# Moving the weight split to one engine, half-tile norms, and partition-major reads of the expert matrices

**Trace summary.** One profiled execution on the slowest core, in us unless ns is written; L12 is line 12 of the kernel. 1 busy time (PEld: TensorE's weight loads), 2 busy tenths in 40 slices (PEclk: granted clock), 3 DMA queues, 4 the chain that ended last, 5 costly groups with the idle time before them and its releaser, 6 DMA issues.

```text
span 1225.7 us, 14458 instructions
## 1 busy us (share of the span) xinstructions
PE 1135.5 (93%) x5590; PEld 876.2 (71%) x5590; DVE 831.4 (68%) x1130; ACT 651.4 (53%) x875; POOL 373.5 (30%) x181
## 2 busy tenths in 40 slices
PE   5999999999998899998889999999999898999976
PEld 4889976787776566665767999767877665666655
DVE  3728788554945667777895478875557546777777
ACT  4254365564532577776433453746535526777753
POOL 3411111132341144445352110213314411444450
PEclk9999899999999999999899998999999999999988
DMA  7643443332542499996437325342345354999931
GB/s 272 223 158 104 164 147 105 137 137 98 189 172 83 161 320 345 338 337 236 160 113 254 129 71 207 138 137 78 129 149 202 107 172 142 345 342 342 340 137 69
DMA packets 140712, 229.48 MB, mean 187 GB/s; under 512 B 6304, under 2 KB 74272, under 8 KB 140640
## 3 DMA queue, kind: packets, MB, share of 16 engines
q1 hardware_dynamic: 137664, 219.90, 52.3%
q0 software_dynamic: 2688, 7.17, 1.9%
q10 hardware_dynamic: 288, 1.43, 0.3%
HBM read 227.43 MB, written 1.05 MB: 186 GB/s over the span
## 4 chain that ended last, share of the span: by engine, by line
PE 64%; DVE 13%; ACT 9%; POOL 6%; DMA 5%; issue 2%; SPq 0%; DVEq 0%; ACTq 0%; POOLq 0%
PE bank L626 16%; PE bank L627 15%; PE bank L630 15%; POOL weight_lo L1500 6%; ACT weight_hi L1186 5%; DMA ring<-in_exp_w_up 5%; DVE weight_lo L1639 4%; PE bank L699 3%; PE bank L705 3%; PE bank L702 2%; PE bank L760 1%; DVE xtok L1881 1%; PE bank L815 1%; DVE h L1928 1%; DVE h L1930 1%
## 5 line engine op out<-in xcount | busy, mean ns | idle before, releaser
L1186 ACT ACTIVATE weight_hi<-ring 128x1024 fp32r<-128x1024 f32 x384 | 395.0, 1056 | 336.3 <-PE bank L627 235.0
L1639 DVE TENSOR_TENSOR weight_lo<-ring,weight_hi 128x1024 fp32r<-128x1024 f32 x276 | 377.9, 1396 | 205.5 <-ACT weight_hi L1186 202.9
L1500 POOL TENSOR_TENSOR weight_lo<-ring,weight_hi 128x1024 fp32r<-128x1024 f32 x108 | 284.2, 2637 | 692.7 <-ACT weight_hi L1186 692.6
L630 PE MATMUL bank<-weight_lo,hT 128*128 128x512 f32 (+1 forms) x576 | 226.2, 393 | 0.0
L626 PE MATMUL bank<-weight_hi,hT_lo 128*128 128x512 f32 x448 | 184.7, 412 | 13.6 <-DVE hT_lo L1650 9.8
L627 PE MATMUL bank<-weight_hi,hT 128*128 128x512 f32 x448 | 181.3, 405 | 0.0
L630 PEld LDWEIGHTS bank<-weight_lo,hT 128*128 128x128 f32 x576 | 112.1, 195 | 25.9
L626 PEld LDWEIGHTS bank<-weight_hi,hT_lo 128*128 128x128 f32 x448 | 86.7, 194 | 40.2 <-DVE hT_lo L1650 8.7
L626 PE MATMUL bank<-weight_hi,hS_lo 128*96 128x512 f32 x256 | 102.8, 401 | 4.8 <-DVE hS_lo L2032 2.3
L627 PE MATMUL bank<-weight_hi,hS 128*96 128x512 f32 x256 | 101.1, 395 | 0.0
L627 PEld LDWEIGHTS bank<-weight_hi,hT 128*128 128x128 f32 x448 | 86.6, 193 | 19.6
(11 more groups left out here) (288 smaller groups left out, 1928.5 us busy)
## 6 DMA issues: line engine op xcount, KB each, us to landing
ring<-in_w_in SPq DMA_DIRECT2D x68, 1024.0 KB, 7.5
ring<-in_exp_w_gate SPq DMA_DIRECT2D x32, 1024.0 KB, 5.6
ring<-in_exp_w_up SPq DMA_DIRECT2D x32, 1024.0 KB, 8.2
ring<-in_exp_w_down SPq DMA_DIRECT2D x32, 1024.0 KB, 6.5
ring<-in_w_branch SPq DMA_DIRECT2D x24, 1024.0 KB, 6.3
ring<-in_w_out SPq DMA_DIRECT2D x8, 1024.0 KB, 6.2
ring<-in_ple_w_gate SPq DMA_DIRECT2D x8, 1024.0 KB, 6.4
lnp<-in_ln_g POOLq DMA_DIRECT2D x6, 512.0 KB, 6.7
```

The source lines that it names most:

```text
L630: return start, mm(out_, reduced(ah), reduced(bl), start=False, stop=last)
L1186: nc.scalar.activation(reduced(hi), whole, ACT.Copy).then_inc(piece_rounded, 1)
L1500: nc.gpsimd.tensor_tensor(reduced(lo), whole, hi, ALU.subtract).then_inc(remainder_ready["pool"], 1)
L1639: V.tensor_tensor(reduced(lo), whole, hi, ALU.subtract).then_inc(remainder_ready["dve"], 1)
```

**Old kernel.**

| | before |
|---|---|
| median of 3 runs | 1229.43 us (1228.73 to 1230.59) |
| profiled execution, its time / its span | 1227.47 / 1225.7 us |
| busy: PE / DVE / ACT / POOL | 1135.5 / 831.4 / 651.4 / 373.5 us |
| subtractions on DVE (L1639, all units in weight_hi) | 276, mean 1396 ns |
| subtractions on POOL (L1500, the same) | 108, mean 2637 ns |
| 430 to 560 us, DVE: subtractions (L1639) | 63, 83.1 us |
| 430 to 560 us, DVE: all else (L2042, L2050, L2058) | 15.9 us |
| PE idle, waiting for a normalised half (L619 for DVE h L1930) | 17.8 us, 7 times |
| PE idle, waiting for a POOL subtraction (L626 for L1500) | 11.0 us, 25 times |

**Task.**

```python
for i in range(2):
    mix = mixing_sublayer(h, ...)           # w_in projections, SSD, attention, pooling, w_branch, w_out
    h = layer_norm(ALPHA * h + mix, ln1_g[i], ln1_b[i])
    # top-1 of 4 groups, then top-2 of 4 experts in it; 16 experts, each
    #   (silu(h @ w_gate[e]) * (h @ w_up[e]) * weight[e]) @ w_down[e]
    #   w_gate, w_up: 1024 x 256, w_down: 256 x 1024
    h = layer_norm(ALPHA * h + hierarchical_moe(h, ...), ln2_g[i], ln2_b[i])
    ple = (p[i] @ ple_w_proj[i]) * sigmoid(h @ ple_w_gate[i])
    h = layer_norm(ALPHA * h + ple, ln3_g[i], ln3_b[i])
```

**Change tried.** VectorE takes nearly all subtractions; GpSimd keeps piece 3 of q0 and of ple_gate0 and piece 0 of ple_gate1. The units with `hi` buffers of their own are now the first of their pair (q0, out0, ple_gate0). Around the norms the halves of a tile are normalised, transposed and split in turn with pieces of weights. The expert matrices are read so that one partition holds neighbouring rows, `(p k)` in place of `(k p)`: 8 KB of a gate or up matrix in one piece where it was eight rows of 1 KB, and 8 KB of a down matrix where it was two rows of 4 KB. TensorE then takes the columns of h and u with strides, to match. The path for overfull groups, which this data does not take, is changed to suit.

```diff
-SECOND = {("q", 1): "early", ("out", 1): "early", ("ple_gate", 1): "late"}
-RING_UNITS = [u for u in SPLIT_UNITS if u not in SECOND]
+OWN = {("q", 0): "early", ("out", 0): "early", ("ple_gate", 0): "late"}
+RING_UNITS = [u for u in SPLIT_UNITS if u not in OWN]
...
 def remainder_on_pool(unit):
 
-    if unit in (("q", 0), ("out", 0), ("ple_gate", 0)):
-        return (1, 2, 3)
-    if unit in SECOND:
-        return (2, 3)
-    return (3,)
+    return {("q", 0): (3,), ("ple_gate", 0): (3,), ("ple_gate", 1): (0,)}.get(unit, ())
...
                     elif kind == "gu":
                         for i, m in enumerate((w_gate, w_up)):
-                            pairs.append((k8[:, :, i * HID:(i + 1) * HID],
-                                          m[L, n // 4, n % 4].rearrange("(k p) n -> p k n", p=P)))
+                            pairs.append((dst[:, i * 2048:(i + 1) * 2048].rearrange("p (k n) -> p k n", k=KT),
+                                          m[L, n // 4, n % 4].rearrange("(p k) n -> p k n", p=P)))
                     elif kind == "down":
                         for i in range(2):
                             e = n + i
                             pairs.append((dst[:, i * 2048:(i + 1) * 2048].rearrange("p (k n) -> p k n", k=2),
-                                          w_down[L, e // 4, e % 4].rearrange("(k p) n -> p k n", p=P)))
+                                          w_down[L, e // 4, e % 4].rearrange("(p k) n -> p k n", p=P)))
...
-                            last = mm(ps(name)[:, 0:NS], h[:, t, d * P:(d + 1) * P], sel[:, t, :],
+                            last = mm(ps(name)[:, 0:NS], h[:, t, d:D:KT], sel[:, t, :],
                                       start=t == 0, stop=t == 1)
...
-                            last = tr(ps(("uT", e))[:, k * CAP:(k + 1) * CAP], u_s[0:CAP, e % 2, k * P:(k + 1) * P],
+                            last = tr(ps(("uT", e))[:, k * CAP:(k + 1) * CAP], u_s[0:CAP, e % 2, k:HID:2],
                                       ident[0:CAP, 0:CAP])
...
                 more = L + 1 < DEPTH
-                remainders(("ple_gate", 0))
                 residual(("acc", 0, 0), 0, 0)
                 moments(0, residual(("acc", 0, 1), 0, 1))
                 normalised(1, 0)
                 transposed_remainder("hT3", hT, hT_lo, 0)
-                remainders(("ple_gate", 1), (0,))
+                remainders(("ple_gate", 1), (1,))
                 residual(("acc", 1, 0), 1, 0)
                 moments(1, residual(("acc", 1, 1), 1, 1))
-                remainders(("ple_gate", 1), (1,))
-                normalised(1, 1)
-                transposed_remainder("hT3", hT, hT_lo, 1)
+                remainders(("ple_gate", 1), (2,))
+                normalised(1, 1, (0,))
+                remainders(("ple_gate", 1), (3,))
+                normalised(1, 1, (1,))
+                transposed_remainder("hT3", hT, hT_lo, 1, (0,))
                 embedded(0, 0)
+                transposed_remainder("hT3", hT, hT_lo, 1, (1,))
                 moments(0, embedded(0, 1))
...
```

More of the change, by code:

```diff
@@ L228, in job_table @@
     jobs.append(("dense", None))
+    for t in range(TT):
+        for j in range(2):
+            job(("hTd", t, j), 6 + j)
     for e in range(NE):
@@ L233, in job_table @@
             for b in range(NE // 2):
-                job(("comb", b), 4 + b % 4)
-            for b in range(NE):
+                job(("comb", b), 4 + b % 2)
+            for b in range(NE - 4):
                 job(("pad", b), 4 + b % 2)
@@ L517, in piece @@
             whole, lo = (x[:, UNIT_AT[unit] % RING, :].rearrange("p (k n) -> p k n", k=KT) for x in (ring, weight_lo))
-            if unit not in SECOND:
+            if unit not in OWN:
                 hi = weight_hi[:, (RING_PIECE_AT[unit] + i) % HI_RING, :]
-            elif SECOND[unit] == "late":
+            elif OWN[unit] == "late":
                 hi = late_hi[:, i, :]
@@ L523, in piece @@
                 hi = (early_hi0, early_hi1)[i // 2][:, i % 2, :]
+            if unit[0] == "gu":
+                ks = slice(2 * i * HID, 2 * (i + 1) * HID)
+                whole, lo = (x[:, UNIT_AT[unit] % RING, :].rearrange("p (a n) -> p a n", a=2)[:, :, ks]
+                             for x in (ring, weight_lo))
+                return whole, lo, hi.rearrange("p (a n) -> p a n", a=2)
             if unit[0] == "xbc":
@@ L639, in token_piece @@
                             ps((name, t))[:, :], (lhs[0][:, k, cols], lhs[1][:, k, cols]), (hi[:, kk, :], lo[:, kk, :]),
-                            k == 0, k == KT - 1, piece_done=unit not in SECOND and t == TT - 1 and kk == 1)
+                            k == 0, k == KT - 1, piece_done=unit not in OWN and t == TT - 1 and kk == 1)
                         if k == 0 and t == released:
@@ L774, in second_tile @@
                     def second_tile(t, n, i):
-                        if (t, n) == (0, 1) and i in (1, 2):
-                            h_transposed("hT1", 1, 0, (i - 1,))
+                        if (t, n, i) == (0, 1, 1):
+                            h_transposed("hT1", 1, 0, (0,))
+                        if (t, n, i) == (1, 0, 0):
+                            h_transposed("hT1", 1, 0, (1,))
                     tokens_by_tile((("q0", ("q", 0)), ("q1", ("q", 1))), h2, "hT1", second_tile)
@@ L1007, in gate_up_piece @@
                         pe.wait_ge(*split(("gu", e), i, L))
-                        _, lo, hi = piece(("gu", e), i)
+                        _, lo, hi = (x.rearrange("p a (k n) -> p k a n", k=2)
+                                     for x in piece(("gu", e), i))
                         slots = slice(e // MOE_E * CAP, (e // MOE_E + 1) * CAP)
@@ L1106, in _ @@
                 with pe.Else():
+                    for t in range(TT):
+                        for j in range(2):
+                            name = ("hTd", t, j)
+                            pe.wait_ge(*free(name, L))
+                            for i in range(4):
+                                last = tr(ps(name)[:, i * P:(i + 1) * P], h[:, t, 4 * j + i:D:KT], ident)
+                            done(last, name)
+                    pe.wait_ge(*taken(("hTd", 1, 1), L))
                     for e in range(0, NE, 2):
@@ L1122, in _ @@
                             free_acc()
-                            pe.sem_inc(bank_full[4], NE // 2)
-                            pe.sem_inc(bank_full[5], NE // 2)
+                            pe.sem_inc(bank_full[4], NE // 2 - 2)
+                            pe.sem_inc(bank_full[5], NE // 2 - 2)
                         arrived(("down", e))
@@ L1143, in after_gate @@
                 def after_gate(t, n, i):
[L1144 to L1148, removed]
+                    if (t, n) == (0, 1) and i in (1, 3):
+                        h_transposed("hT3", 1, 2, (i // 2,))
+                    if (t, n) == (1, 1) and i in (2, 3) and L + 1 < DEPTH:
+                        h_transposed("hT1", 0, 0, (i - 2,), L + 1)
                 h_transposed("hT3", 0, 2)
@@ L1168, in _, with evict_split @@
             for L in range(DEPTH):
-                def evict_split(name, dst, t, L=L):
-                    for j in range(2):
+                def evict_split(name, dst, t, halves=range(2), L=L):
+                    for j in halves:
                         act.wait_ge(*full((name, t, j), L))
@@ L1344, in _ @@
                 rounding(("branch", 1))
-                rounding(("out", 0), (0, 1, 2))
+                rounding(("out", 0))
+                rounding(("out", 1), (0, 1, 2))
                 evict_split("mT", hT, 0)
-                rounding(("out", 0), (3,))
+                rounding(("out", 1), (3,))
                 evict_split("mT", hT, 1)
-                rounding(("out", 1))
                 def ln_sqrt(i, t):
@@ L1446, in _ @@
                 with act.Else():
+                    for t in range(TT):
+                        for j in range(2):
+                            act.wait_ge(*full(("hTd", t, j), L))
+                            ev(hT_plain[:, 4 * j:4 * j + 4, t * P:(t + 1) * P], ("hTd", t, j), L,
+                               in_=ps(("hTd", t, j)).rearrange("p (a b) -> p a b", a=4))
                     for e in range(NE):
@@ L1459, in _ @@
                     act.sem_inc(piece_rounded, PIECES * len(MOE_UNITS))
+                    act.wait_ge(act_ready, L * NE + NE)
                     rounding(("ple_gate", 0))
@@ L1465, in _ @@
                 more = L + 1 < DEPTH
-                rounding(("ple_gate", 1), (0, 1))
+                rounding(("ple_gate", 1))
                 ln_sqrt(1, 0)
-                rounding(("ple_gate", 1), (2,))
                 evict_split("hT3", hT, 0)
-                rounding(("ple_gate", 1), (3,))
                 ln_sqrt(1, 1)
+                ple_gate(0, 0)
+                if more:
+                    rounding(("q", 0), (0, 1), L + 1)
                 evict_split("hT3", hT, 1)
-                ple_gate(0, 0)
                 ple_gate(0, 1)
```

(71 more changed lines are left out.)

30 lines of the change are left out of this document (7 added, 23 removed).

**After the run.** The edit saved 1.6% of the run time.

The changed kernel took 1209.38 us (median of 4, 1207.54 to 1211.92) against 1230.01 us (median of 4, 1228.73 to 1232.25): a ratio of 0.9835, 95% interval 0.9816 to 0.9853. It is 20.6 us faster. Its profiled execution took 1208.35 us, with a span of 1206.6 us.

What follows compares the result with a forecast made beforehand. Transfers were taken to bound the expert stage at 18.6 us a pair. Gains of 14 us there and 20 us around the norms, together 34 us off 1230.01 us, gave 1195 us, range 1176 to 1214.

Steps and rivals of the forecast that it cites:

- 14 us from the expert stage: Expert stage: a pair falls to 17.7 us, a gain of 0.9 us for each of 16 pairs, 14 us.
- 20 us around the norms: Norms, layer boundary, merge and output projection: less contention with GpSimd quiet and halves interleaved gains 20 us.
- 4 us were forecast for the merge and output projection: Before merge and output projection: of GpSimd waits totalling 11.0 us over the kernel, perhaps 4 us are won.
- 16 us after the experts and at the layer boundary: Norms behind the experts: each layer wins some 6 us after the experts, the layer boundary 4 us.
- I expect 17.7 us a pair: Expert stage: transfers at 15.7 us, PE and DVE at 17.0 us overlap imperfectly, giving 17.7 us a pair.
- reads at 401 GB/s or more: Expert stage: partition-major reads at this rate need 15.7 us a pair, so transfers stop being the limit.
- That the transfers set the pace before: Expert stage before: DMA engines 1.00 busy at 339 GB/s need 18.6 us a pair; PE only about 17.0 us.
- The rival to the other side: Expert stage: DVE becomes the bound at 19.5 us a pair, norms win nothing, kernel 1243 us; slower given 0.06.

**Why the prediction was right in its range and wrong in one of its two terms.**

The forecast was 1195 us, between 1176 and 1214; 1209.4 us were measured. The gain was put at 34 us and came to 20.6. It had two terms: 14 us from the expert stage and 20 us around the norms. One came, the other did not. That the time still fell inside the range is owed to its width of 38 us, not to the working.

- **The main cause of the measured gain: GpSimd's subtractions left the merge and the norms.** With only those before the first norm put back on GpSimd the kernel took 1217.5 us, with only those at the norms after the experts put back 1222.1 us, against 1209.4 us; the kernel before took 1230.0 us. (The second costs more than the change had won there, 11.5 against 10.6 us in the stretches concerned, as q's pieces then slow the next norm's passes too.) Two things were wrong with them there. GpSimd needed 2.3 to 3.4 us for a piece that VectorE does in 1.22 us when it is undisturbed, and it had three of out0 in a row on the chain that PE waited for (8.07 us). And beside them a normalising pass of VectorE took 2.83 us instead of 0.73; it took 3.21 us again when GpSimd's subtractions were put back there.
- **The forecast of 20 us around the norms was nearly right in size.** The stretches there won 6.9 + 6.8 us before the router and 5.0 + 5.6 us after the experts, 24.3 us. The split among them was not: 4 us were forecast for the merge and output projection, where 13.7 us came, and 16 us after the experts and at the layer boundary, where 10.6 us came. The size for the merge was taken from PE's waits that name GpSimd (11.0 us in the whole kernel). In that stretch of one layer only 2.0 us of them do; the chain that ended last there ran for 13.1 us through GpSimd's subtractions, and it is the chain that should have been priced. Some 4 us of the merge's gain stayed when the engine was put back; they go with the new order of the out pieces, which no run undid by itself. And not all of PE's wait at a norm is contention: with GpSimd's piece of each expert unit alone put back, the passes had their usual 0.75 us and PE still waited 4.0 us for a normalised half, as VectorE idled 2.92 us for a square root that stood behind ScalarE's late weight roundings.
- **The step that failed: "I expect 17.7 us a pair", a gain of 14 us in the expert stage.** It rested on reads at 401 GB/s or more freeing the pace for PE and VectorE, both at 17.0 us. A pair of experts takes 18.7 us, and the stage grew by 2.2 and 1.9 us in the two layers. The sums of work were about right (PE was busy for 17.5 us of the 18.7, VectorE for 16.3), but they do not set the pace; the order of VectorE's program does. The subtraction of the second expert's transposed activations (uT) stands behind two subtractions of down pieces where one stood before, and PE waits 0.85 us for it in each pair, 13.6 us in 16 waits. With that one instruction moved up, the wait fell from 6.0 to 0.8 us in 130 us and the stage took 129.7 / 128.2 us instead of 135 in the fastest execution (1196.1 us for the kernel), which is 18.0 and 17.8 us a pair. The median with the new reads did not show it (1207.7 us). With the old reads it did: 1204.8 us with the instruction moved, 1211.5 us without.
- **That the transfers set the pace before is not shown.** The prediction read it from DMA engines 1.00 busy at 339 GB/s. With only the old reads put back in the changed kernel they were 1.00 busy too, at 336 GB/s, while PE waited 6.6 us in 130 us for the uT subtraction; with that instruction moved the same share carried 342 GB/s. With the new reads and GpSimd's share of the experts as before, the stage took 138.2 / 133.8 us, no less than the 132.9 / 133.1 us before (the slowest of four executions, so a hint only). What lies below the old reads is small: the stage with the moved instruction took 131.9 / 132.5 us with them and 129.7 / 128.2 us with the new ones, in the fastest execution. That was not had reliably: the new reads gave 1196 to 1214 us, the old ones 1202 to 1206 us, and one traced layer with the new ones took 137.6 us, with ScalarE waiting 31.6 us for transfers. The rate of 401 GB/s, read from a stretch of 2.4 us, was never the mean of a stage: the best means with the new reads, over 124 us or more, are 353 and 356 GB/s.
- **What was not foreseen:** the attention stretch grew by 2.5 us a layer. There PE now has one wait of 2.3 us for a small VectorE instruction (it adds the bias to the time steps of the SSD part and empties a PSUM bank) that it did not have before. Four subtractions of one gate unit stand before it, where three stood; that this makes it late is argued from the program, not shown by a run.
- **The rival to the other side** (VectorE in every step of the experts, 19.5 us a pair, 1243 us) was of the right kind, a hold-up in VectorE's program, with 18.7 us a pair; it fell short because the norms did win. Its price was not worked out from the traces: half a microsecond for each of twelve pieces alone would add 6 us to VectorE's 17.0, not 2.5.

**What to carry to other kernels.**

When work moves from a parallel engine into another one's program, a balance of busy time tells whether it fits and not what it delays: look for the short instruction that another engine waits for and see how many long ones now stand before it. A slow helper engine is dearest where a chain is serial (a norm, a merge), both by its own length and by what it does to the neighbour's passes with two SBUF inputs, and there its pieces should go first. DMA engines that are 1.00 busy with short rows do not yet show that the transfers are the limit. And a limit that is lifted is worth only the distance to the next one; work that out in the stage's own trace before counting on it.

**What the runs showed of the hardware that was not expected.**

- Reads in pieces of 8 KB did not raise the rate of the stage: 337 GB/s with the DMA engines 0.88 busy, where rows of 1 and 4 KB gave 339 GB/s at 1.00 busy. At best a stage reached 356 GB/s. With the same rows of 1 and 4 KB a share of 1.00 went with 336 GB/s in one order of VectorE's program and with 342 GB/s in another.
- The spread of a kernel's executions follows neither the reads nor the order alone. With the 8 KB reads it was 4.4 us (1207.5 to 1211.9, the changed kernel), 17.7 us (1196.1 to 1213.8, with the instruction moved) and 16.5 us (1202.1 to 1218.6, with GpSimd's share back in the experts). With the old reads it was 12.2 us (1207.2 to 1219.4) and, with the instruction moved, 3.8 us (1202.4 to 1206.2). Two layers of one execution differed by 9 us in the same stage. The cause is open.
- Strided columns for PE cost nothing that shows outside the experts: the stretch from the router to the first transposes of u, which holds the sorting matmuls on h with a step of 8, took 39.1 / 38.9 us with strides and 39.0 / 38.8 us with the old reads without them.
